# Fusing the score and output work of linear-attention head pairs into their state scan, and splitting the head normalization over the next pair

## The chip, the cores and the metric

The kernel runs on the 8 cores of one Trainium2 chip. Each core executes the same program on its own data (cores 0 to 3: four prompt sequences of 256 positions each; cores 4 to 7: one latent sample of 1024 positions each). The metric is the device time in microseconds of the slowest core. Engines are called as in the profile: PE (matrix engine; PEld its weight loads), DVE (vector), ACT (scalar, activations), POOL and SP (here they only issue transfers). Each engine executes its own queue of instructions in order and waits on semaphores.

## What is computed

Two layers of a trunk with 1024 channels. Each layer has a modulated layer norm, one input projection into three groups of token mixers, an output projection, and a SwiGLU feed-forward part. The mixers that matter here are retention (6 heads) and HGRN2 (6 heads), each run forward and backward over the positions, 64 by 64 states. Cut to what matters, retention is:

```
scores = einsum('bhid,bhjd->bhij', qc, kc) * decay
o = einsum('bhij,bhjv->bhiv', scores, vc) + einsum('bhid,bhdv->bhiv', qc * xi, S)
S = g_chunk * S + einsum('bhjd,bhjv->bhdv', kc * zeta, vc)
...
o_r = merge(_headnorm(o_fw + flip(o_bw)) * silu(rg))
```

HGRN2 has the same form with a forget gate per channel and position, and a root-mean-square norm (no mean) at the end. The final states of both directions are outputs too.

## The kernel before, in words

Everything is written by hand as a list of operations (`P.op(engine, fn, reads, writes)`). A small class turns the names read and written into semaphore waits. It never reorders: the order of the list is the order on each engine's queue. A wait of PE on PE is left out; a wait of DVE on DVE is kept.

A core holds 1024 positions, as 8 tiles `t` of 128. Heads are worked on in pairs (128 channels), 3 pairs of retention and then 3 of HGRN2 per layer, 12 pairs in all. The work of one pair is:

1. Preparation. Retention: ACT makes a swapped copy of the weights (L717), SP loads the rope table into `t32[:, 0:2]` (L720, 1 MB), PE projects q and k into `PB0` and `PB1` in four half-steps (L446, L727), DVE applies rope (L730 to L734) and then the decays (L741, L745), PE transposes k into `PT5`, DVE evacuates it (L754), v and gate are projected (L458, L446) and the gate passes Silu (L760). For pairs 0 and 1 the decay tables of the next pair follow (`ret_tables`, L688 to L701). HGRN2: gate projection (L452) and Silu (L778), v (L458, L647, L651), block copies of v (L655), q with Silu (L784), and for each direction a projection with Sigmoid (L797), Ln (L804), a scan along the positions (L807), exponentials (L818 to L822), products (L828 to L839), transposes (L673) and their evacuation by ACT (L843).
2. `gla_pair`, first loop (the scan): 8 steps, two directions each. Forward takes tile `s`, backward tile `7 - s`. PE forms `PU = k^T v` (L481 or L489) in one of two banks, DVE multiplies it with a block mask into `um` (L484 or L492), and then for each of the tile's n chunks (n=4 for HGRN2 with chunks of 32, n=1 for retention) DVE updates the state (L514) and ACT copies it as bf16 into `sbfall` (L523), which has room for all 32 states of both directions.
3. `gla_pair`, second loop: for t = 0 to 8, `scores(t)` (PE L537, DVE mask L541 into `pbuf`) and `outputs(t-1)` (PE L554 with `vh`, L563 with the states), both directions summed in one bank; ACT copies it to `oacc` in `t32[:, 0]` (L567).
4. `finish_pair`: `norm_stats` squares `oacc` (L387, and a bf16 copy L386 for retention), PE sums over each head (L390, L393) into `PB0` to `PB3`, ACT and DVE make mean and inverse deviation (L400 to L411), DVE applies them and the gate (L664 to L668). All this is issued before anything of the next pair.

The state copies, the score matmuls and the outputs use the banks `PB0` to `PB3`, `PS4` and `PU0`, `PU1`. The gate is always kept in `pool` buffer `OPB[8]`. All weights come through a ring `wring` whose loads POOL issues ahead of use.

Of the kernel before, what the change touches and what calls it, by code (L numbers as in the profile page):

```python
# [7 lines left out]
F32 = mybir.dt.float32  # L8
# [24 lines left out]
NPOOL = 30  # L33
# [126 lines left out]
def build_program(stop=None):  # L160
# [28 lines left out]
    with st:  # L189
# [18 lines left out]
        sbfall = sb("sbfall", [128, 2, 32, 128], BF16)  # L208
# [124 lines left out]
        P.op("dve", lambda e: e.memset(sbfall[:].rearrange("p a b c -> p (a b c)"), 0.0), writes=["SBA%d_%d" % (d_, t_) for d_ in range(2) for t_ in range(8)])  # L333
# [46 lines left out]
        def norm_stats(chunks, chunk_keys, ones_ap, ones_key, center, mean_t, rstd_t, tmpb_all):  # L380
# [15 lines left out]
            mean, rstd = tt(mean_t), tt(rstd_t)  # L396
            for tb in range(2):
                sl = slice(tb * 512, (tb + 1) * 512)
                if center:
                    P.op("act", lambda e, tb=tb, sl=sl: e.activation(out=mean[:, sl], in_=PB[tb][:], func=AF.Copy),  # L400
                         reads=["PB%d" % tb], writes=["T%d_%d" % (mean_t, tb)])
                    P.op("dve", lambda e, sl=sl: e.tensor_tensor(out=rstd[:, sl], in0=mean[:, sl], in1=mean[:, sl], op=ALU.mult),
                         reads=["T%d_%d" % (mean_t, tb)], writes=["T%d_%d" % (rstd_t, tb)])
                    P.op("dve", lambda e, tb=tb, sl=sl: e.tensor_tensor(out=rstd[:, sl], in0=PB[2 + tb][:], in1=rstd[:, sl], op=ALU.subtract),
                         reads=["PB%d" % (2 + tb), "T%d_%d" % (rstd_t, tb)], writes=["T%d_%d" % (rstd_t, tb)])
                    P.op("act", lambda e, sl=sl: e.activation(out=rstd[:, sl], in_=rstd[:, sl], func=AF.Ln, bias=epsc, scale=1.0),
                         reads=["T%d_%d" % (rstd_t, tb), "epsc"], writes=["T%d_%d" % (rstd_t, tb)])
                else:
                    P.op("act", lambda e, tb=tb, sl=sl: e.activation(out=rstd[:, sl], in_=PB[2 + tb][:], func=AF.Ln, bias=epsc, scale=1.0),
                         reads=["PB%d" % (2 + tb), "epsc"], writes=["T%d_%d" % (rstd_t, tb)])  # L410
                P.op("act", lambda e, sl=sl: e.activation(out=rstd[:, sl], in_=rstd[:, sl], func=AF.Exp, scale=-0.5),  # L411
                     reads=["T%d_%d" % (rstd_t, tb)], writes=["T%d_%d" % (rstd_t, tb)])
# [49 lines left out]
        def gla_pair(l, p, csz, qq, kkh, ks, masks, s0_d, os_d, mcol_off, gate_b, kind):  # L462
# [3 lines left out]
            oacc = tt(0)  # L466
            cur = {}
            um = tt(1)
            for d in range(2):
                g0 = 0 if d == 0 else G - 1  # L470
                P.op("sp", lambda e, d=d: e.dma_start(out=sst[:, d, 1, :], in_=s0_d[l, d, p]), writes=["S%d_1" % d], dma="s0_%d" % d)
                P.op("act", lambda e, d=d, g0=g0: e.activation(out=sbfall[:, d, g0, :], in_=sst[:, d, 1, :], func=AF.Copy),
                     reads=["S%d_1" % d], writes=["SBA%d_%d" % (d, g0 // n)])
                cur[d] = 1
            for s in range(8):
                for d in range(2):
                    t = s if d == 0 else 7 - s
                    hk = "_%d" % (t // 4)
                    ub = (s * 2 + d) % 2
                    if csz == 32:  # L480
                        P.op("pe", lambda e, d=d, t=t, ub=ub: e.matmul(PU[ub][:], lhsT=pool[:, ks[d], t * 128:(t + 1) * 128],  # L481
                                                                       rhs=vblk[:, t, :, :].rearrange("p a b -> p (a b)"), start=True, stop=True),
                             reads=["B%d%s" % (ks[d], hk), "vblk"], writes=["PU%d" % ub])
                        P.op("dve", lambda e, ub=ub: e.tensor_tensor(out=um[:, ub * 512:(ub + 1) * 512].rearrange("p (c v) -> p c v", c=4),  # L484
                                                                     in0=PU[ub][:].rearrange("p (c v) -> p c v", c=4),
                                                                     in1=ctab[:, C_BM:C_BM + 128].unsqueeze(1).to_broadcast([128, 4, 128]), op=ALU.mult),
                             reads=["PU%d" % ub, "ctab"], writes=["T1_%d" % ub])
                    else:
                        P.op("pe", lambda e, d=d, t=t, ub=ub: e.matmul(PU[ub][:, 0:128], lhsT=pool[:, ks[d], t * 128:(t + 1) * 128],  # L489
                                                                       rhs=vbuf[:, t, :], start=True, stop=True),  # L490
                             reads=["B%d%s" % (ks[d], hk), "vbuf"], writes=["PU%d" % ub])
                        P.op("dve", lambda e, ub=ub: e.tensor_tensor(out=um[:, ub * 512:ub * 512 + 128], in0=PU[ub][:, 0:128],  # L492
                                                                     in1=ctab[:, C_BM:C_BM + 128], op=ALU.mult),
                             reads=["PU%d" % ub, "ctab"], writes=["T1_%d" % ub])
                    order = range(n) if d == 0 else range(n - 1, -1, -1)
                    for c in order:
# [8 lines left out]
                        else:  # L505
# [15 lines left out]
                        if not last:  # L521
                            mk = C_MB if nxt_boundary else C_MB + 1
                            P.op("act", lambda e, d=d, ni=ni, gn=gn, mk=mk: e.activation(out=sbfall[:, d, gn, :], in_=sst[:, d, ni, :],  # L523
                                                                                      func=AF.Identity, scale=ctab[:, mk:mk + 1]),
                                 reads=["S%d_%d" % (d, ni), "ctab"], writes=["SBA%d_%d" % (d, gn // n)])
                        cur[d] = ni
            SCB = [[PS4, PB[3]], [PB[2], PU[0]]]
            SCK = [["PS4", "PB3"], ["PB2", "PU0"]]
            OAB, OAK = [PB[0], PB[1]], ["PB0", "PB1"]

            def scores(t):
                tsl = slice(t * 128, (t + 1) * 128)
                hk = "_%d" % (t // 4)
                par = t % 2
                for d in range(2):
                    for h in range(2):
                        P.op("pe", lambda e, d=d, h=h, par=par, tsl=tsl: e.matmul(SCB[d][par][:, h * 128:(h + 1) * 128], lhsT=pool[:, kkh[d][h], tsl],  # L537
                                                                                 rhs=pool[:, qq[d], tsl], start=True, stop=True),
                             reads=["B%d%s" % (kkh[d][h], hk), "B%d%s" % (qq[d], hk)], writes=[SCK[d][par]])
                for d in range(2):  # L540
                    P.op("dve", lambda e, d=d, par=par: e.tensor_tensor(  # L541
                            out=pbuf[:, par, 2 * d:2 * d + 2, :], in0=SCB[d][par][:, 0:256].rearrange("p (h c) -> p h c", h=2),
                            in1=ctab[:, masks[d]:masks[d] + 128].unsqueeze(1).to_broadcast([128, 2, 128]), op=ALU.mult),
                         reads=[SCK[d][par], "ctab"], writes=["pbuf%d_%d" % (par, d)])

            def outputs(t):
                tsl = slice(t * 128, (t + 1) * 128)
                hk = "_%d" % (t // 4)
                par = t % 2
                osl = OAB[par][:, 0:128]  # L550
                first = True
# [534 lines left out]
```

How the kernel before makes its waits and increments, by code:

```python
            def run_engine(e, eo):  # L102
                wm = {}
                def do_waits(deps):
                    need = {}
                    for d in deps:
                        if d[0] == "eng":
                            if d[1] == "pe" and e == "pe":
                                continue
                            k = ("eng", d[1])
                            v = count[(d[1], d[2])]
                        else:
                            k = ("dma", d[1])
                            v = 16 * d[2]
                        if v > need.get(k, 0):
                            need[k] = v
                    for k, v in need.items():
                        if wm.get(k, 0) >= v:
                            continue
                        wm[k] = v
                        s = sem_e[k[1]] if k[0] == "eng" else sem_d[k[1]]
                        eo.wait_ge(s, v)
                for o in per_eng[e]:
                    do_waits(o["deps"])
                    ins = o["fn"](eo)
                    if o["dma"] is not None:
                        ins.then_inc(sem_d[o["dma"]], 16)
                    elif o["signal"]:
                        ins.then_inc(sem_e[e], 1)
                if e == "sp":
                    do_waits(list(final_events) + [("dma", k, g) for k, g in dma_gen.items()])
```

## Time and profile before

| | |
|---|---|
| median of 2 runs | 2129.61 us (2125.45 to 2133.77) |
| the profiled execution, its own time | 2128.01 us |
| its span (slowest core, core 7) | 2126.5 us |
| spans of all cores | 2110.8 to 2126.5 us |
| PE matmul busy in the span | 1210.4 us (57%) |
| DVE busy | 1029.1 us (48%) |
| ACT busy | 812.8 us (38%) |

Times in timeline rows count from the start of the span; a row gives start, duration, engine, source line, operation, what is written from what, shapes and count, and in brackets how long the engine had been idle and what ended that. A row of busy time by stretch gives the stretch, its length, busy us and instructions of PE, PEld, DVE, ACT and POOL, the granted clock, the busy share of the transfer engines and GB/s. Granted clock (PEclk) is a share of 2.4 GHz; 0.50 is 1.2 GHz.

### The profile page before, as it was taken

The numbers are of one execution on the slowest core, as the hardware profiler recorded it, in microseconds if no ns is written. First come the engines' busy times: TensorE is split into PE (matmuls) and PEld (weight loads), VectorE is DVE, ScalarE is ACT, GpSimd is POOL, SyncE is SP. The second block draws the span as 40 slices with busy tenths as digits, with TensorE's granted clock in tenths as the row PEclk, the third lists the DMA queues.
The fourth block names the chain that finished last, engine by engine and source line by source line (L and its number), as shares of the span: only waits on it lengthen the run. The fifth ranks groups of instructions, "written<-read, shape, count | busy, mean of one in ns | idle before, by whom it ended". The sixth has DMA issues, their size and how long they took to land.

```text
span 2126.5 us, 24008 instructions; the slowest of 8 cores (2110.8 to 2126.5 us)
## 1 busy us (share of the span) xinstructions
PE 1210.4 (57%) x7058; PEld 601.0 (28%) x7058; DVE 1029.1 (48%) x1811; ACT 812.8 (38%) x1482; POOL 146.0 (7%) x158
## 2 busy tenths in 40 slices
PE   3125666525252745999923666652525274599993
PEld 2112333303030312444411343330303031244442
DVE  2050666575656575211245166657575657421125
ACT  1032433454555353111233344345454535311124
POOL 1101100000000000111010110000000000011100
PEclk9977877756575777999955777775756577799996
DMA  7955622110101111656896663211010111165641
GB/s 168 149 80 86 69 49 48 22 27 7 25 8 25 26 20 20 80 68 60 101 130 98 92 65 52 46 21 26 7 27 7 26 24 20 20 80 69 60 41 79
DMA packets 207759, 113.20 MB, mean 53 GB/s; under 512 B 105104, under 2 KB 204688, under 8 KB 206736
## 3 DMA queue, kind: packets, MB, share of 16 engines
q0 software_dynamic: 186752, 87.57, 34.2%
q1 hardware_dynamic: 20880, 24.10, 3.5%
q8 instruction: 60, 0.98, 0.2%
q14 instruction: 67, 0.55, 0.1%
HBM read 188.72 MB, written 10.49 MB: 94 GB/s over the span
## 4 chain that ended last, share of the span: by engine, by line
PE 47%; DVE 21%; issue 11%; DMA 10%; ACT 9%; DVEq 1%; ACTq 0%; POOL 0%; SPq 0%; POOLq 0%
PE PB L892 7%; PE PB L906 7%; PE PB L888 7%; DMA wring<-w_mod 6%; PE PB L446 5%; DVE sst L514 5%; DVE t L484 3%; DVE t L428 3%; PE PB L865 3%; DMA wring<-w_in 2%; PE PB L458 2%; PE PB L727 2%; PE PB L554 2%; PE PB L393 2%; PE PB L390 2%
## 5 line engine op out<-in xcount | busy, mean ns | idle before, releaser
L523 ACT ACTIVATE sbfall<-sst,ctab_sb 128x128 bf16<-128x128 f32 x456 | 180.6, 401 | 117.9 <-DVE sst L514 95.1
L514 DVE SCALAR_TENSOR_TENSOR sst<-sst,dmt,t 128x128 f32<-128x128 f32 x480 | 168.7, 351 | 74.5 <-DVE sst L514 27.2
L888 PE MATMUL PB<-pool,wring 128*128 128x512 bf16 x704 | 172.1, 384 | 45.2 <-ACT pool L432 45.2
L897 DVE TENSOR_TENSOR pool<-PB,sgtb 128x512 bf16<-128x512 f32 x88 | 60.8, 691 | 248.7 <-PE PB L892 245.6
L892 PE MATMUL PB<-pool,wring 128*128 128x512 bf16 x704 | 169.5, 384 | 0.0
L446 PE MATMUL PB<-pool,wring 128*128 128x512 bf16 x576 | 151.6, 421 | 16.2 <-DMA wring<-w_in 15.3
L906 PE MATMUL PB<-pool,wring 128*128 128x512 bf16 x704 | 152.3, 379 | 0.0
L481 PE MATMUL PU<-vblk,pool 128*128 128x512 bf16 x96 | 55.5, 591 | 164.2 <-DVE t L484 149.4
L896 ACT ACTIVATE sgtb<-PB 128x512 bf16<-128x512 f32 x88 | 52.5, 597 | 246.6 <-PE PB L888 243.5
L855 DVE SCALAR_TENSOR_TENSOR xT<-xT,t 128x512 f32<-128x512 f32 x64 | 44.3, 692 | 169.9 <-ACT t L853 169.9
L673 PE MATMUL PT<-identb,pool 128*128 128x128 bf16 x144 | 18.9, 288 | 188.9 <-DVE dmt L828 135.1
L386 ACT ACTIVATE pool<-xT 128x1024 bf16<-128x1024 f32 x64 | 66.2, 1053 | 131.2 <-PE PB L390 129.4
L853 ACT ACTIVATE t<-PB,modt 128x512 f32<-128x512 f32 x64 | 44.0, 687 | 175.8 <-PE PB L906 133.6
L888 PEld LDWEIGHTS PB<-pool,wring 128*128 128x128 bf16 x704 | 69.2, 98 | 134.7 <-issue 54.0
L390 PE MATMUL PB<-pool,onesD 128*128 128x512 bf16 x128 | 57.7, 451 | 65.6 <-ACT pool L386 63.8
L892 PEld LDWEIGHTS PB<-pool,wring 128*128 128x128 bf16 x704 | 69.6, 99 | 84.9 <-issue 3.7
L906 PEld LDWEIGHTS PB<-pool,wring 128*128 128x128 bf16 x704 | 68.9, 98 | 83.1
L446 PEld LDWEIGHTS PB<-pool,wring 128*128 128x128 bf16 x576 | 60.6, 107 | 96.9 <-issue 46.2
L582 PE MATMUL PB<-scb,wring 128*128 128x1 bf16 x768 | 23.1, 165 | 113.8 <-DMA wring<-w_mod 113.5
L430 DVE TENSOR_TENSOR t<-t 128x1024 f32<-128x1024 f32 x64 | 78.4, 1225 | 10.2 <-ACT t L411 4.3
L458 PE MATMUL PB<-wring,pool 128*128 128x128 bf16 (+1 forms) x512 | 54.5, 271 | 49.1 <-ACT pool L432 48.4
L387 DVE TENSOR_TENSOR pool<-xT 128x1024 bf16<-128x1024 f32 x64 | 76.0, 1222 | 12.4 <-PE PB L393 12.2
(161 smaller groups left out, 2122.2 us busy)
## 6 DMA issues: line engine op xcount, KB each, us to landing
wring<-w_mod POOLq DMA_DIRECT2D x24, 1024.0 KB, 17.9
wring<-w_in POOLq DMA_DIRECT2D x54, 256.0 KB, 4.6
wring<-w_gate POOLq DMA_DIRECT2D x22, 512.0 KB, 5.9
wring<-w_up POOLq DMA_DIRECT2D x22, 512.0 KB, 7.9
wring<-w_down POOLq DMA_DIRECT2D x16, 704.0 KB, 8.1
wring<-dftL POOLq DMA_DIRECT2D x8, 1024.0 KB, 13.2
t<-rope SPq DMA_DIRECT2D x6, 1024.0 KB, 4.9
t<-x SPq DMA_DIRECT2D x8, 512.0 KB, 7.6
```

Source lines behind the costliest of these rows:

```text
L386: P.op("act", lambda e, ch=ch, xb=xb: e.activation(out=xb, in_=ch, func=AF.Copy), reads=ck, writes=K2("B%d" % tmpb[0]))
L387: P.op("dve", lambda e, ch=ch, xq=xq: e.tensor_tensor(out=xq, in0=ch, in1=ch, op=ALU.mult), reads=ck, writes=K2("B%d" % tmpb[1]))
L390: P.op("pe", lambda e, tb=tb, xb=xb, ci=ci: e.matmul(PB[tb][:], lhsT=ones_ap, rhs=xb[:, tb * 512:(tb + 1) * 512], start=(ci == 0), stop=(c ...
L428: P.op("dve", lambda e, k=k, tmp=tmp: e.tensor_tensor(out=tmp, in0=xT[:, k, :], in1=mean, op=ALU.subtract), reads=XK(k) + K2("T0"), writes ...
L430: P.op("dve", lambda e, tmp=tmp: e.tensor_tensor(out=tmp, in0=tmp, in1=rstd, op=ALU.mult), reads=K2("T%d" % tq) + K2("T1"), writes=K2("T%d ...
L446: P.op("pe", lambda e, k=k: e.matmul(PB[bank][:], lhsT=wsl(ws, k * n_ + c0, k * n_ + c0 + 128), rhs=pool[:, HB[k], tb * 512:(tb + 1) * 512 ...
L458: P.op("pe", lambda e, k=k: e.matmul(out_ap, lhsT=pool[:, HB[k], t * 128:(t + 1) * 128], rhs=wsl(ws, k * n + c0, k * n + c0 + ncols), star ...
L514: P.op("dve", lambda e, d=d, si=si, ni=ni, dcol=dcol, ucol=ucol: e.scalar_tensor_tensor(out=sst[:, d, ni, :], in0=sst[:, d, si, :], scalar ...
L523: P.op("act", lambda e, d=d, ni=ni, gn=gn, mk=mk: e.activation(out=sbfall[:, d, gn, :], in_=sst[:, d, ni, :], func=AF.Identity, scale=ctab ...
L888: P.op("pe", lambda e, k=k, wsg=wsg, jj=jj, n=n, sl=sl, bg=bg: e.matmul(PB[bg][:], lhsT=wsl(wsg, k * n + jj * 128, k * n + (jj + 1) * 128) ...
L892: P.op("pe", lambda e, k=k, wsu=wsu, jj=jj, n=n, sl=sl, bu=bu: e.matmul(PB[bu][:], lhsT=wsl(wsu, k * n + jj * 128, k * n + (jj + 1) * 128) ...
L906: P.op("pe", lambda e, ws=ws, j=j, tb=tb, bank=bank: e.matmul(PB[bank][:], lhsT=wsl(ws, j * 128, (j + 1) * 128), rhs=pool[:, AB[j], tb * 5 ...
```

## The change

The two loops of `gla_pair` become one. For each step and direction the list now has: `PU`, the two score matmuls, the `um` mask, the score mask, the n state updates with their copies, then the output matmuls of the same tile and direction. Each direction has a bank for its outputs. The first direction that reaches a tile has its output copied to `oacc` by ACT; the second one's is added by DVE. States go to `sbr`, a ring of 8 slots per direction, in place of `sbfall` (and its memset at the start goes). `oacc`, mean and inverse deviation have a buffer of their own, `fbuf`. The gate alternates between two buffers from pair to pair.

`norm_stats` is split in `norm_stats_a` (squares and matmuls) and `norm_stats_b` (the rest). `finish_pair` puts three stages on a list `pending` and runs the first at once. The second and third are run at fixed points of the next pair's preparation: for retention after the weight swap and after rope, for HGRN2 after the v projection and after the q Silu. All that is pending is run before `gla_pair` and after the last pair.

```diff
+            SCB, SCK = [PS4, PB[3]], ["PS4", "PB3"]
+            OAB, OAK = [PB[0], PB[1]], ["PB0", "PB1"]
             for s in range(8):
                 for d in range(2):
                     t = s if d == 0 else 7 - s
...
+                    P.op("pe", lambda e, d=d, t=t: e.matmul(PU[d][:], lhsT=pool[:, ks[d], ...],
+                         writes=["PU%d" % d])
+                    for h in range(2):
+                        P.op("pe", ... e.matmul(SCB[d][:, h * 128:(h + 1) * 128], ...
+                             writes=[SCK[d]])
+                    P.op("dve", ... out=um[:, d * 512:(d + 1) * 512] ...
+                         reads=["PU%d" % d, "ctab"], writes=["T1_%d" % d])
+                    P.op("dve", ... out=pbuf[:, par, 2 * d:2 * d + 2, :], in0=SCB[d] ...
+                         reads=[SCK[d], "ctab"], writes=["pbuf%d_%d" % (par, d)])
                     for c in order:
...
-                            P.op("act", ... out=sbfall[:, d, gn, :], in_=sst[:, d, ni, :],
+                            P.op("act", ... out=sbr[:, d, gn % NR, :], in_=sst[:, d, ni, :],
+                    osl = OAB[d][:, 0:128]
                     for h in range(2):
+                        P.op("pe", ... e.matmul(osl, lhsT=vh[:, h, t, :], rhs=pbuf[:, par, 2 * d + h, :],
+                             reads=["vh", "pbuf%d_%d" % (par, d)], writes=[OAK[d]])
+                    for c in range(n):
+                        P.op("pe", ... e.matmul(OAB[d][:, c * csz:(c + 1) * csz], lhsT=sbr[:, d, g % NR, :], ...
+                             reads=["SBR%d_%d" % (d, g % NR), ...], writes=[OAK[d]])
+                    if t not in written:
+                        P.op("act", ... e.activation(out=oacc[:, tsl], in_=osl, func=AF.Copy)
+                        written.add(t)
+                    else:
+                        P.op("dve", ... e.tensor_tensor(out=oacc[:, tsl], in0=oacc[:, tsl], in1=osl, op=ALU.add)
-            for t in range(9):
-                if t < 8:
-                    scores(t)
-                if t >= 1:
-                    outputs(t - 1)
...
+                flush_all()
+                pending.extend([st1, st2, st3])
+                flush_one()
...
-                gate_b = OPB[8]
+                gate_b = OPB[8] if p % 2 == 0 else 30
...
-                gate_b = OPB[8]
+                gate_b = OPB[8] if p % 2 == 1 else 30
```

## Rows read from the trace of the kernel before

**Rows 1.** The page: busy us of each engine, share of the span, instructions.

```profile
PE 1210.4 (57%) x7058; PEld 601.0 (28%) x7058; DVE 1029.1 (48%) x1811; ACT 812.8 (38%) x1482; POOL 146.0 (7%) x158
```

**Rows 2.** Busy time by stretch: retention scan, its outputs, HGRN2 scan, its outputs.

```profile
240.50:251.30 10.80, 4.58 (x23) 2.17 (x22) 8.83 (x32) 6.41 (x18) 1.75 (x2) 0.50 0.79 99
251.30:259.70 8.40, 7.14 (x72) 6.10 (x72) 5.85 (x17) 2.13 (x8) 0.87 (x1) 0.70 0.75 81
...
555.50:597.66 42.16, 9.63 (x23) 2.30 (x23) 32.19 (x81) 26.29 (x71) 0.00 (x0) 0.50 0.04 12
597.66:605.85 8.19, 6.91 (x120) 5.97 (x120) 5.94 (x17) 2.40 (x9) 0.00 (x0) 0.79 0.09 24
```

**Rows 3.** Timeline of a HGRN2 scan: its start, and one turn.

```profile
554.75 0.63 PE L481 MATMUL PU<-vblk,pool 128*128 128x512 bf16 x1
...
555.49 0.69 DVE L484 TENSOR_TENSOR t<-PU,ctab_sb 128x512 f32<-128x512 f32 x1 [1.27 <-PE PU L481]
...
563.83 0.68 DVE L484 TENSOR_TENSOR t<-PU,ctab_sb 128x512 f32<-128x512 f32 x1
...
564.68 0.35 DVE L514 SCALAR_TENSOR_TENSOR sst<-sst,dmt,t 128x128 f32<-128x128 f32 x1 [0.17 <-DVE t L484]
565.13 0.40 ACT L523 ACTIVATE sbfall<-sst,ctab_sb 128x128 bf16<-128x128 f32 x1 [0.72 <-DVE sst L514]
565.21 0.35 DVE L514 SCALAR_TENSOR_TENSOR sst<-sst,dmt,t 128x128 f32<-128x128 f32 x1 [0.17 <-DVE sst L514]
...
566.52 0.68 DVE L484 TENSOR_TENSOR t<-PU,ctab_sb 128x512 f32<-128x512 f32 x1
```

**Rows 4.** Timeline of the same pair: score/output loop, its start and end.

```profile
597.66 0.42 DVE L541 TENSOR_TENSOR pbuf<-PS,ctab_sb 128x256 bf16<-128x256 f32 x1
597.99 0.74 DVE L541 TENSOR_TENSOR pbuf<-PB,ctab_sb 128x256 bf16<-128x256 f32 x2
...
598.22 0.70 PE L554 MATMUL PB<-pbuf,vh 128*128 128x128 bf16 x4 [4.55 <-DVE pbuf L541]
...
598.72 0.42 PE L563 MATMUL PB<-pool,sbfall 128*128 128x32 bf16 x8
...
605.95 1.23 DVE L387 TENSOR_TENSOR pool<-t 128x1024 bf16<-128x1024 f32 x1 [1.22 <-ACT t L567]
```

**Rows 5.** Timeline of a retention pair: first mask, last outer product, scores, end.

```profile
240.51 0.29 DVE L492 TENSOR_TENSOR t<-PU,ctab_sb 128x128 f32<-128x128 f32 x1 [3.69 <-PE PU L489]
...
249.70 0.27 PE L489 MATMUL PU<-vbuf,pool 128*128 128x128 bf16 x1 [0.46 <-DVE t L492]
...
249.75 0.42 PE L537 MATMUL PS<-pool 128*128 128x128 bf16 x2
...
259.89 1.23 DVE L387 TENSOR_TENSOR pool<-t 128x1024 bf16<-128x1024 f32 x1 [1.06 <-ACT t L567]
```

**Rows 6.** Timeline between pairs: retention 1 to 2, and into HGRN2 2.

```profile
332.80 2.19 ACT L717 ACTIVATE pool<-wring 128x1024 bf16<-128x1024 bf16 x2
...
335.13 3.41 PE L727 MATMUL PB<-pool 128*128 128x512 bf16 x8 [6.01 <-ACT pool L717]
...
338.06 0.69 DVE L730 TENSOR_TENSOR t<-PB,t 128x512 f32<-128x512 f32 x1 [2.45 <-DMA t<-rope]
...
358.55 3.26 DVE L754 TENSOR_TENSOR pool<-PT,dect 128x128 bf16<-128x128 bf16 x16
...
623.46 1.28 ACT L797 ACT_TABLE_LOAD   x1 [1.11 <-PE PB L446]
...
624.75 1.09 ACT L797 ACTIVATE t<-PB 128x512 f32<-128x512 f32 x2
```

**Rows 7.** Chain that ended last, retention 2 to HGRN2 0: start, us, what.

```profile
388.06 0.91 PE PU L458 x16
...
398.64 3.57 PE PU L458 x32
```

**Rows 8.** Groups by line: the Exp of the inverse deviation; busy, mean ns | idle.

```profile
L411 ACT ACTIVATE t<-t 128x512 f32<-128x512 f32 x40 | 25.2, 629 | 3.7
```

More of the change, by code:

```diff
@@ L460, in tm_proj_tile, with flush_one, flush_all, gla_pair @@
                      reads=[*WK(ws), "B%d_%d" % (HB[k], t // 4)], writes=[out_key])
-        def gla_pair(l, p, csz, qq, kkh, ks, masks, s0_d, os_d, mcol_off, gate_b, kind):
+        pending = []
+        def flush_one():
+            if pending:
+                pending.pop(0)()
+        def flush_all():
+            while pending:
+                pending.pop(0)()
+        def gla_pair(l, p, csz, qq, kkh, ks, masks, s0_d, os_d, dmi, kind):
             n = 128 // csz
@@ L477, in gla_pair @@
                     t = s if d == 0 else 7 - s
+                    tsl = slice(t * 128, (t + 1) * 128)
                     hk = "_%d" % (t // 4)
-                    ub = (s * 2 + d) % 2
+                    par = s % 2
                     if csz == 32:
[L481 to L487, printed above, removed]
-                    else:
[L489 to L494, printed above, removed]
@@ new lines, in gla_pair @@
+                        P.op("pe", lambda e, d=d, t=t: e.matmul(PU[d][:], lhsT=pool[:, ks[d], t * 128:(t + 1) * 128],
+                                                                rhs=vblk[:, t, :, :].rearrange("p a b -> p (a b)"), start=True, stop=True),
+                             reads=["B%d%s" % (ks[d], hk), "vblk"], writes=["PU%d" % d])
+                    else:
+                        P.op("pe", lambda e, d=d, t=t: e.matmul(PU[d][:, 0:128], lhsT=pool[:, ks[d], t * 128:(t + 1) * 128],
+                                                                rhs=vbuf[:, t, :], start=True, stop=True),
+                             reads=["B%d%s" % (ks[d], hk), "vbuf"], writes=["PU%d" % d])
@@ L526, in gla_pair @@
                         cur[d] = ni
[L527 to L535, printed above, removed]
-                    for h in range(2):
[L537 to L551, printed above, removed]
-                for d in range(2):
-                    for h in range(2):
-                        P.op("pe", lambda e, d=d, h=h, t=t, par=par, osl=osl, first=first: e.matmul(osl, lhsT=vh[:, h, t, :], rhs=pbuf[:, par, 2 * d + h, :],
-                                                                                                start=first, stop=False),
-                             reads=["vh", "pbuf%d_%d" % (par, d)], writes=[OAK[par]])
-                        first = False
-                for d in range(2):
+                    osl = OAB[d][:, 0:128]
```

113 lines of the change are left out of this document (72 added, 41 removed).

## The prediction

> **What bounds the kernel now.** I read the page first: PE is busy 57% of the span of 2126.5 us and DVE 48% [rows 1]. No engine is full over the span, so I went by stage. The change touches only the twelve head pairs (3 retention and 3 HGRN2 pairs in each of 2 layers), so I cut one pair of each kind into stretches with the view of busy time by stretch [rows 2]. A HGRN2 pair is a scan of 42.2 us, in which DVE is busy 32.2 us and PE only 9.6, and then the score/output loop of 8.2 us. A retention pair is 10.8 us and then 8.4 us; in its scan DVE is busy 8.8 us. So the scan is bound by DVE, and the score/output work stands in line behind it, although PE was nearly free while the scan ran. Both scans run at clock 0.50, the lower of the two levels (1.2 of 2.4 GHz).
>
> Then I read the timeline of one turn of the HGRN2 scan (one tile, one direction) [rows 3]. The mask product `um` starts at 563.83, the next at 566.52: 2.69 us a turn. `um` to the first state update is 0.85 us, one state update to the next 0.53 us (each waits for the one before it). ScalarE copies the state to bf16, starting 0.10 us after the update ends, 0.40 us long. What makes this turn short is what is missing: PE has only the outer product `PU`, and it issues that for the next turn as soon as `um` has read the other bank, so DVE never waits for PE or ScalarE.
>
> **The change, part by part.**
>
> *1. The fused loop.* The count of matmuls, masks and state updates stays. What changes is the order in PE's queue: `PU`, two scores, then the two products with `vh` (they wait for the masked scores `pbuf`), then n products with the states `sbr`, then `PU` of the next turn. For HGRN2 (n=4) the tile's states are made within this same turn: three of the four come from its first three updates. So the next `PU` now stands behind a matmul that waits for a ScalarE copy that waits for the third update, and the next `um` waits for that `PU`. Double buffering of `PU` no longer helps, because PE is in order. One turn as a chain, counted from the start of `PU`:
> - `PU` to `um`: 0.74 (554.75 to 555.49) [rows 3].
> - `um` to the score mask: 0.60. A mask lasts 0.42 and the next starts 0.33 later [rows 4], so independent DVE work overlaps by 0.09; `um` lasts 0.69.
> - score mask to first update: 0.33 (same rows). The mask itself is nearly free: 0.60 + 0.33 = 0.93 against 0.85 before.
> - two further updates: 2 x 0.53 = 1.05, and the third's own length, 0.35.
> - to ScalarE 0.10, the copy 0.40 [rows 3], to PE 0.14. I take 0.14 from mask end (597.66 + 0.42 = 598.08) to matmul (598.22) [rows 4], and from ScalarE's copy of the weights (332.80 + 2.19) to its matmul (335.13) [rows 6].
> - state matmuls before the next `PU`: eight take 0.42 with the tail of the last, of which about 0.05 each is issue [rows 4]. Forward only the last one waits for the last state (0.05); backward the first one does, so all four follow (0.19).
>
> Sum: 3.76 forward, 3.90 backward, 3.83 on average, 61.3 us for 16 turns. The fourth update runs under this chain. At the start ScalarE is still busy evacuating the transposes and copies the initial states, which I let cost 1.0 us once, since now a PE product waits for it. So 62.3 us stands against 605.95 - 555.49 = 50.5 us from the first `um` to the square that opens the normalization [rows 3, 4]: **+11.8 us a pair, +71 us for six**. Bounds: a granted clock of 2.4 GHz in the loop would shorten `PU` by about 0.2 us a turn (its 512 columns last 0.43 at 1.2 GHz), so +8 without the entry term; a further 0.25 us a turn for waits that I miss gives +16.
>
> *2. The same for retention (n=1).* The state that the output needs is from the turn before, so the chain is shorter: `PU` to `um` 0.29 (249.70 + 0.27 and a step) or the two score matmuls, which end 0.47 after the start of `PU` [rows 5], +0.05 to DVE; the score mask 0.42; 0.14 to PE; two `vh` products and one state product at 0.107 each, the pitch at the lower clock. That is 0.52 + 0.42 + 0.14 + 0.32 = 1.40 us. In the second half of the turns a DVE add takes the place of ScalarE's copy. It waits for this turn's outputs and is queued ahead of the next `um`: about 0.11 late for eight turns in sixteen. So 16 x 1.45 = 23.3, with 0.3 for the entry 23.6, against 259.89 - 240.51 = 19.4 [rows 5]: **+4.2 us a pair, +25 for six**. Bounds: at the higher clock the pitches halve and it is about +0.5; with 0.2 more a turn +7. In HGRN2 the same adds lie in DVE's new idle time (about 1 us before each `um`) and cost nothing; without that cover 8 x 0.29 us a pair (the length of the like product in [rows 5]).
>
> *3. Deferred normalization.* Stage 1 (square, statistics matmuls) stays where it was; stages 2 and 3 move into the next pair's preparation.
> - Retention to retention (4 times). Before, the weight swap on ScalarE (332.80) stands behind the whole statistics chain, PE waits until 335.13 and the rope table until 338.06 [rows 6]. Now the swap comes first, the rope transfer needs only the scan's tile, and PE's second projection waits for ScalarE's copy of the second mean out of `PB1`: about 4 us earlier. But stage 3, three full-width DVE products (1.23 us each as in [rows 4], 1.3 with the wait between), is queued ahead of the operand products. After pair 0 the decay tables cover most of it (net -2.7 with 1 us exposed). In the third pair DVE's last product, 358.55 + 3.26 = 361.81, is what PE waits for, so all 3.9 is exposed: net -0.8.
> - Retention to HGRN2 (twice). The gate buffer now alternates, so the gate's Silu needn't wait for the last product on the old gate. PE had done its half of `vbuf` at 388.97, and the second half began only at 398.64 [rows 7]: some 8 us. Much is given back: stage 2 with its two DVE round trips (about 8 us with the loads, by the durations in [rows 3, 4, 6, 8]: two PSUM copies, four DVE products, two Ln, two Exp, two loads, partly overlapping) now stands on ScalarE's queue between `vh` and the q Silu. Net -3.
> - HGRN2 to HGRN2 (4 times). There PE's gate projection was the limit and the statistics lay beside it, for nothing. Now ScalarE runs Ln, Exp, Ln, Exp (4 x 0.63 = 2.5 us [rows 8]) between `vh` and the q Silu, with two more table loads of 1.28 us, ahead of the sigmoid that began loading at 623.46 [rows 6]. PE's projections leave that queue about 3 us to spare of the 5.1 (2.5 + 2 x 1.28): +1.9 each, rounded down for the overlap. Stage 3 on DVE lies in its wait for the sigmoid.
> - After the last pair all is flushed at once, as before.
>
> Sum per layer: -2.7 - 0.8 - 3 + 3.8 = -2.7, **-5 us in all**. Bounds: -25 if the loads and stage 2 are covered everywhere, +10 if nothing of the earlier starts lasts.
>
> The table load lasts 1.28 us in the row, and the next activation (624.75) starts 0.01 after it ends [rows 6]. The Trainium skill (ScalarE: Activation LUTs, What ACT_TABLE_LOAD costs) gives the same load and adds a drain of about 1.38 us to each switch. By it the twelve added loads would cost 32 us rather than 15 of ScalarE's time; the trace shows no such gap behind them, so I leave it out.
>
> *4. The rest.* The removed memset of the big state buffer lies at the very start, where PE waits for weights; the ring `sbr` of 8 slots is reused two turns later, when its readers are long done. Both at nothing; were the memset exposed, it would give back a few us once, inside the range.
>
> Total: +71 + 25 - 5 = **+91 us**. The profiled execution took 2128.0 us (1.5 more than its span); the median of the runs is 2129.6. So 2219 for the profiled one and 2220 for the median.
>
> **Rivals.**
>
> *A. The overlap works (faster).* For it: the two loops have different bounds, and PE and ScalarE have room in the scan [rows 2]. If PE's output matmuls never kept the next `PU` back, the HGRN2 loop would cost one turn of 2.69 + 0.08 us sixteen times, 44.3 instead of 50.5, and the retention loop about 16 x 0.66 (its scan's pitch, 10.8/16) + 16 x 0.33 for the masks, 15.8 instead of 19.4. That is -6.2 and -3.6 a pair, -59 in all, with part 3 about -64: 2066 us. Against it: the order in which the loop hands work to PE, and that three states of the tile are made in the same turn. It would decide only if the outputs were issued a turn later. The rule of the Trainium skill (Perfetto Trace Analysis, Optimization Strategy) that interleaving regimes with different busiest engines may help speaks for this rival; it leaves out what an in-order queue does to the interleaving. Chance 4%.
>
> *B. The chain is there, but is paid for.* PE is now fed in every turn, the clock is granted at 2.4 GHz in the loops, and the deferral gives its best: 6 x 8 + 6 x 0.5 - 25 = +26: 2156. For it: the clock rose within the dense score/output loop (mean 0.79 [rows 2]). Against: PE would be busy some 1.6 us of 3.8, far less than there. The Trainium skill says the same in its way (TensorE: Matmul & The Clock Gate, HAM oscillation): idle stretches between bursts keep the array at the lower level. Chance 10%.
>
> *C. The serial turn is worse than its sum.* Each of the waits costs a semaphore step that the old loop hid, the adds aren't covered, and the projections after a loop start cold: 6 x 16 + 6 x 7 + 10 = +148: 2278. Chance 11%.
>
> **How the numbers follow.** The forecast (likeliest, 75%) is 2220 us. The range for 8 in 10 goes from 2168 (the low bounds of parts 1 and 2 with half of B's gain in the transitions, +38) to 2265 (between forecast and C). A measurement of this kernel tells about 2%, some 43 us, from no change. Faster by over 2%: rival A, 4%. Within 2%: rival B and the low edge, 9%. Slower by over 2%: 87%.
>
> **What would show each step.** In the changed profile: a turn of the HGRN2 loop of about 3.8 us instead of 2.69 and of the retention loop about 1.4; `PU` on PE released not by `um` but standing behind output matmuls whose releaser is ScalarE's state copy; DVE idle about 1 us before each `um`, put down to PE; masks and adds spread through the loop, and no separate loop behind it; twelve more table loads; PE's second retention projection some 4 us earlier after a pair. The prediction is wrong if `um` follows `um` in under 3 us, if the clock in the loops reads 1.0, or if the transitions move by more than 25 us in all.

## The result, and the profile after

The changed kernel takes 2210.04 us (median of 11 runs, 2204.86 to 2329.76), the kernel before 2128.31 us on the same chip (10 runs, 2125.02 to 2152.65). The ratio is 1.0367, 95% interval 1.0337 to 1.0396: 3.7% slower. The forecast was 2220 us, range 2168 to 2265. Some executions are some per cent longer because the cores of one die, or of both, run at a lower granted clock; they are left out of every ratio and of the medians of the experiments, and e5's row in the table below is of a core on the undisturbed die of such an execution. The span of the profiled execution is 2206.2 us, on core 4; all rows below but the first are of core 7 (span 2204.3), since those of before are.

The page's line of busy times, which answers to [rows 1]. It is of core 4, whose trace holds 104 matmul records fewer than core 7's (x6954 for x7058), so PE's figure can't be compared with that of before:

```profile
PE 1240.4 (56%) x6954; PEld 605.8 (27%) x7058; DVE 1039.8 (47%) x1906; ACT 822.9 (37%) x1490; POOL 146.3 (7%) x158
```

DVE and ACT are each busy 10 us longer, in a span 80 us longer. For DVE it is the 96 adds (27.6 us), less the memset that went (6.9 us) and some closer packing; for ACT it is eight more table loads, 56 where there were 48. So the new time is waiting, not work. The view of busy time by stretch, with the columns of [rows 2], shows where: the first retention loop, then stretches of the first and second HGRN2 loop (those loops go from 452.54 to 512.37 and from 572.15 to 632.37; the first stretch runs 5.6 us past its loop, the second starts 2.9 us into its own).

```profile
241.17:266.00 24.83, 12.56 (x94) 8.65 (x93) 15.95 (x56) 8.46 (x26) 3.50 (x4) 0.50 0.54 63
458.90:518.00 59.10, 24.66 (x141) 10.81 (x142) 36.75 (x95) 24.45 (x64) 0.00 (x0) 0.50 0.04 12
575.00:633.00 58.00, 21.98 (x138) 9.95 (x138) 37.97 (x100) 26.26 (x70) 0.00 (x0) 0.50 0.03 10
```

In the old scan DVE was busy 32.2 of 42.2 us; now it is busy 38.0 of 58.0, at the same clock of 0.50. Of the twelve fused loops ten read 0.50, and the two of the third retention pairs 0.54. The timeline of one HGRN2 turn, which answers to [rows 3] (from two windows that meet at 462.9):

```profile
459.84 0.59 PE L502 MATMUL PU<-vblk,pool 128*128 128x512 bf16 x1
...
460.53 0.69 DVE L514 TENSOR_TENSOR t<-PU,ctab_sb 128x512 f32<-128x512 f32 x1 [0.92 <-PE PS L510]
461.14 0.41 DVE L522 TENSOR_TENSOR pbuf<-PS,ctab_sb 128x256 bf16<-128x256 f32 x1
461.47 0.34 DVE L545 SCALAR_TENSOR_TENSOR sst<-sst,dmt,t 128x128 f32<-128x128 f32 x1
...
461.70 0.37 PE L560 MATMUL PB<-pbuf,vh 128*128 128x128 bf16 x2 [1.06 <-DVE pbuf L522]
...
461.99 0.35 DVE L545 SCALAR_TENSOR_TENSOR sst<-sst,dmt,t 128x128 f32<-128x128 f32 x1 [0.17 <-DVE sst L545]
...
462.51 0.35 DVE L545 SCALAR_TENSOR_TENSOR sst<-sst,dmt,t 128x128 f32<-128x128 f32 x1 [0.17 <-DVE sst L545]
...
462.96 0.40 ACT L554 ACTIVATE sbr<-sst,ctab_sb 128x128 bf16<-128x128 f32 x1
...
463.50 0.18 PE L566 MATMUL PB<-pool,sbr 128*128 128x32 bf16 x1 [0.34 <-ACT sbr L554]
...
463.53 0.59 PE L502 MATMUL PU<-vblk,pool 128*128 128x512 bf16 x1
...
464.22 0.69 DVE L514 TENSOR_TENSOR t<-PU,ctab_sb 128x512 f32<-128x512 f32 x1 [0.84 <-PE PB L510]
```

Read it as a chain: `PU` 459.84, mask 460.53, third update 462.51, its copy 462.96 to 463.36, the last state matmul 463.50, and 0.03 later the next `PU`. That `PU` waits for nothing of its own (the row has no bracket); it stood in line. The turn is 3.69 us, where [rows 3] had 2.69; over all six loops a turn is 3.74 us on average, where it was 2.65. The groups by line say the same over the whole span (busy, mean ns | idle before, releasers):

```profile
L566 PE MATMUL PB<-pool,sbr 128*128 128x32 bf16 (+1 forms) x480 | 80.2, 215 | 118.5 <-ACT sbr L554 110.8 <-ACT sbr L492 6.4
L560 PE MATMUL PB<-pbuf,vh 128*128 128x128 bf16 x384 | 71.2, 288 | 175.9 <-DVE pbuf L522 160.9 <-DVE sst L545 15.0
L514 DVE TENSOR_TENSOR t<-PU,ctab_sb 128x512 f32<-128x512 f32 x96 | 66.4, 691 | 60.4 <-PE PS L510 30.2 <-PE PB L510 25.0
```

PE stands 294 us before output matmuls, and DVE 60 us before the HGRN2 masks, where it stood 9 us before the change.

The timeline of a retention turn, in the loop that answers to [rows 5]:

```profile
241.17 0.29 DVE L519 TENSOR_TENSOR t<-PU,ctab_sb 128x128 f32<-128x128 f32 x1 [5.01 <-PE PS L510]
...
241.38 0.42 DVE L522 TENSOR_TENSOR pbuf<-PS,ctab_sb 128x256 bf16<-128x256 f32 x1
...
241.95 0.37 PE L560 MATMUL PB<-pbuf,vh 128*128 128x128 bf16 x2 [0.68 <-DVE pbuf L522]
...
242.23 0.31 PE L506 MATMUL PU<-vbuf,pool 128*128 128x128 bf16 x1
...
242.65 0.29 DVE L519 TENSOR_TENSOR t<-PU,ctab_sb 128x128 f32<-128x128 f32 x1 [0.58 <-PE PB L510]
```

1.48 us from mask to mask, with PE waiting for the score mask and DVE for PE in turn.

All runs are compared by one table, made from timeline rows of DVE on core 7: a pair goes from its first mask to the square L387, a gap from that square to the next pair's first mask (us, means over the two layers, and for pairs over the three of a layer). "Sum" is 2 x (3 retention + 3 HGRN2 pairs + the five gaps), less that of before. Pairs of one kernel differ by up to 1.2 us among themselves.

| kernel | ret. pair | HGRN2 pair | ret 0-1 | ret 1-2 | ret-HGRN2 | HG 0-1 | HG 1-2 | sum |
|---|---|---|---|---|---|---|---|---|
| before | 19.84 | 51.07 | 43.6 | 38.4 | 64.2 | 56.6 | 55.9 | 0 |
| after | 24.77 | 59.97 | 37.3 | 36.2 | 63.8 | 59.9 | 59.8 | +79 |
| e1 | 15.21 | 45.63 | 37.3 | 36.2 | 65.3 | 59.3 | 59.7 | -62 |
| e2 | 23.95 | 51.84 | 38.0 | 36.0 | 63.6 | 58.6 | 57.8 | +20 |
| e3 | 24.64 | 59.97 | 43.1 | 38.2 | 60.5 | 56.0 | 55.9 | +72 |
| e4 | 24.57 | 60.06 | 37.3 | 36.1 | 64.2 | 59.4 | 59.5 | +78 |
| e5 | 25.02 | 60.04 | 37.3 | 36.3 | 61.6 | 56.0 | 56.1 | +62 |
| e6 | 14.79 | 36.54 | 37.2 | 35.9 | 61.0 | 55.6 | 55.7 | -144 |
| e7 | 15.27 | 45.78 | 37.5 | 36.2 | 60.7 | 56.2 | 56.3 | -83 |
| e8 | 16.49 | 38.12 | 43.6 | 38.7 | 64.0 | 57.2 | 57.5 | -93 |

For the changed kernel +79 stands against 77.8 between the two spans of core 7: the table holds the whole difference. Pairs cost +83, gaps give back 4. For other kernels the span of core 7 differs from the sum by 2 to 15 us, which lie ahead of the first pair, between the layers and behind the last pair.

### The profile page after: what moved, and what is told of

The parts are those of the page before. It is cut to its first block, busy times and chain, and to the rows that moved or that the text cites. A ratio compares the mean times of both kernels' runs of the same rounds, so it can differ in the third digit from the quotient of the medians.

```text
span 2206.2 us, 23897 instructions; the slowest of 8 cores (2191.2 to 2206.2 us)
## 1 busy us (share of the span) xinstructions
PE 1240.4 (56%) x6954; PEld 605.8 (27%) x7058; DVE 1039.8 (47%) x1906; ACT 822.9 (37%) x1490; POOL 146.3 (7%) x158
## 4 chain that ended last, share of the span: by engine, by line
PE 45%; DVE 21%; issue 12%; ACT 10%; DMA 10%; DVEq 1%; ACTq 0%; another core or an unknown queue 0%; POOL 0%; SPq 0%; POOLq 0%
PE PB L908 7%; PE PB L922 7%; PE PB L904 7%; DMA wring<-w_mod 5%; PE PB L452 5%; DVE sst L545 4%; ACT sbr L554 3%; DVE t L434 3%; PE PB L881 3%; DMA wring<-w_in 2%; DVE pbuf L522 2%; PE PB L737 2%; PE PB L393 2%; PE PU L502 2%; PE PB L560 2%
## 5 line engine op out<-in xcount | busy, mean ns | idle before, releaser
L554 ACT ACTIVATE sbr<-sst,ctab_sb 128x128 bf16<-128x128 f32 x456 | 180.8, 401 | 258.1 <-DVE sst L545 235.8
L560 PE MATMUL PB<-pbuf,vh 128*128 128x128 bf16 x384 | 71.2, 288 | 176.0 <-DVE pbuf L522 161.1
L566 PE MATMUL PB<-pool,sbr 128*128 128x32 bf16 (+1 forms) x480 | 80.1, 215 | 118.5 <-ACT sbr L554 110.9
L912 ACT ACTIVATE sgtb<-PB 128x512 bf16<-128x512 f32 x88 | 52.6, 597 | 246.9 <-PE PB L904 240.5
L514 DVE TENSOR_TENSOR t<-PU,ctab_sb 128x512 f32<-128x512 f32 x96 | 66.4, 692 | 60.3 <-PE PS L510 30.2
L390 PE MATMUL PB<-pool,onesD 128*128 128x512 bf16 x122 | 54.2, 444 | 60.0 <-ACT pool L386 59.8
L560 PEld LDWEIGHTS PB<-pbuf,vh 128*128 128x128 bf16 x384 | 26.3, 105 | 221.2 <-issue 221.2
```

Of the source, the lines that this page charges most:

```text
L514: P.op("dve", lambda e, d=d: e.tensor_tensor(out=um[:, d * 512:(d + 1) * 512].rearrange("p (c v) -> p c v", c=4), in0=PU[d][:].rearrange(" ...
L560: P.op("pe", lambda e, d=d, h=h, t=t, par=par, osl=osl: e.matmul(osl, lhsT=vh[:, h, t, :], rhs=pbuf[:, par, 2 * d + h, :], start=(h == 0), ...
L566: P.op("pe", lambda e, d=d, g=g, c=c, csl=csl: e.matmul(OAB[d][:, c * csz:(c + 1) * csz], lhsT=sbr[:, d, g % NR, :], rhs=pool[:, qq[d], cs ...
```

## The experiments

**e1: outputs one turn later.** Same instructions, same buffers, same deferral; only the place in the list of the output matmuls changes, and with it that of the copy or add behind them. If the cause is PE's queue order, this must make the change a gain.

```diff
+            turns = [(s, d) for s in range(8) for d in range(2)]
+            for k, (s, d) in enumerate(turns):
+                f_pu(s, d)
+                f_sc(s, d)
+                f_mask(s, d)
+                f_scan(s, d)
+                if k > 0:
+                    f_out(*turns[k - 1])
+            f_out(*turns[-1])
```

> Same work as the changed kernel; only the output matmuls (and their copy or add) of a turn are listed one turn later, behind the PU and scores of the next turn. Queue theory (the loss is PE's in-order queue: the next PU stands behind outputs that wait for this turn's states): DVE paces the turn again, HGRN2 turn 3.65 -> about 2.9 us and pair 60.0 -> 47.5, retention turn 1.52 -> 0.9 and pair 24.8 -> 16.5; 6 x 12.5 + 6 x 8.3 = 125 us off, about 2085 us. Rival 1 (the loss is the DVE and ACT work moved into the turn: masks, adds, copies): the work is unchanged, so over 2190 us. Rival 2 (the deferral is the loss): unchanged too, over 2190 us.

2059.22 us (4 runs), 0.9684 of before, interval 0.967 to 0.9699: the way was forecast and the gain was larger, by 26 us, since the pairs came to 45.6 and 15.2 us instead of 47.5 and 16.5. Its timeline, from mask to mask over one whole turn:

```profile
427.62 0.69 DVE L525 TENSOR_TENSOR t<-PU,ctab_sb 128x512 f32<-128x512 f32 x1 [0.19 <-PE PB L515]
...
430.25 0.68 DVE L525 TENSOR_TENSOR t<-PU,ctab_sb 128x512 f32<-128x512 f32 x1
```

and the group of that line:

```profile
L525 DVE TENSOR_TENSOR t<-PU,ctab_sb 128x512 f32<-128x512 f32 x96 | 65.7, 684 | 8.8 <-PE PS L515 7.6 <-PE PB L515 1.1
```

2.63 us in this turn (2.72 on average in the first half of a loop, 2.87 in the second, where DVE has the adds), and DVE's wait before the mask falls from 60.4 to 8.8 us. The gaps are those of the changed kernel within 2 us in all. Of the 151 us between the two kernels the pairs make 143; the rest lies outside the table. That settles the cause: not the fusion, but where the outputs stand in it. The edit moves DVE's add along with PE's matmuls; e4 shows that in the changed kernel the add costs next to nothing, so it is PE's order that counts there. In the retention loops the granted clock changed too, to between 0.50 and 0.84, but that isn't the cause: the one at 0.50 (1213.80 to 1229.15) took 15.35 us, the one at 0.84 (292.70 to 307.67) 14.97.

**e2: only `PU` ahead.** The outputs stay in their own turn, but the next turn's `PU` is listed ahead of them.

```diff
+            f_pu(*turns[0])
             for k, (s, d) in enumerate(turns):
-                f_pu(s, d)
...
-                if k > 0:
-                    f_out(*turns[k - 1])
-            f_out(*turns[-1])
+                if k < 15:
+                    f_pu(*turns[k + 1])
+                f_out(s, d)
```

> Only the PU matmul of the next turn is moved ahead of this turn's outputs; its scores stay behind them. Queue theory: um no longer waits, but the score mask still does, and it stands ahead of the state updates on DVE: the chain from the last output matmul to the score mask is 0.5 us instead of 1.3, so the HGRN2 turn is 2.9 to 3.0 us and the pair 48 us; retention, whose chain went through the score mask already, stays near it: turn 1.43, pair 23 to 24 us. About 2130 us. Rival 1 (work in the turn): 2200 us and both turns as in the changed kernel.

2151.52 us (one run), 21 more than expected. Retention came out as expected, the HGRN2 pair at 51.8 instead of 48. The masks of one loop, first and second half, show why:

```profile
453.79 0.68 DVE L525 TENSOR_TENSOR t<-PU,ctab_sb 128x512 f32<-128x512 f32 x1
456.55 0.68 DVE L525 TENSOR_TENSOR t<-PU,ctab_sb 128x512 f32<-128x512 f32 x1
...
482.91 0.68 DVE L525 TENSOR_TENSOR t<-PU,ctab_sb 128x512 f32<-128x512 f32 x1
486.47 0.68 DVE L525 TENSOR_TENSOR t<-PU,ctab_sb 128x512 f32<-128x512 f32 x1
```

and the group of the add, which DVE does only in the second half:

```profile
L598 DVE TENSOR_TENSOR fbuf<-fbuf,PB 128x128 f32<-128x128 f32 x96 | 27.6, 287 | 48.5 <-PE PB L515 21.7 <-PE PS L515 18.7 <-PE PB L589 6.1
```

2.76 us a turn, then 3.56 (on average 2.92 and 3.53). Freed of one serial link, the turn finds the next: DVE's add waits for this turn's outputs with the next mask queued behind it (48.5 us idle). I had costed the add as covered; it is so in the changed kernel (e4) and no longer here.

**e3: the fused loop without deferral.**

```diff
                 pending.extend([st1, st2, st3])
-                flush_one()
+                flush_all()
```

> The fused loop alone: all three stages of the normalization are issued at once, as before the change. From the gaps between pairs (retention to retention 4 to 6.8 us shorter after the change, into HGRN2 about the same, HGRN2 to HGRN2 3.5 longer) the deferral is worth about 4 us of gain in all: 2214 us, gaps between pairs back at 43.5, 38.5, 64, 57, 56. Rival 2 (the deferral is a good part of the loss): under 2180 us.

2198.36 and 2198.81 us, 11 below the changed kernel, where I had expected 4 above it: the deferral doesn't gain a few us, it costs some. The table's sums give 7 of the 11. In the table, deferral gains 5.8 and 2.0 in the two gaps into a retention pair and loses 3.3, 3.9 and 3.9 in the three into a HGRN2 pair. The gap from retention to HGRN2 is 3.7 shorter than before the change (64.2 to 60.5) even so. In the old trace the gate's Silu waits 2.86 us for the last product on the old gate (its table load at 395.63, released by DVE L668); in e3 that load starts 0.02 us after the Exp before it and ahead of the product. So the alternating gate buffer accounts for most of the 3.7.

**e4: no add on DVE.** The second direction's outputs are copied over the first's by ACT; the sum of the two directions is left out.

```diff
-                        P.op("dve", lambda e, osl=osl, tsl=tsl: e.tensor_tensor(out=oacc[:, tsl], in0=oacc[:, tsl], in1=osl, op=ALU.add),
+                        P.op("act", lambda e, osl=osl, tsl=tsl: e.activation(out=oacc[:, tsl], in_=osl, func=AF.Copy),
```

> The kernel leaves out the sum of the two directions: the second direction's outputs are copied over the first's by ACT instead of added by DVE. Queue theory: the adds lie in DVE's idle time in HGRN2 (nothing) and cost about 0.1 us in 8 turns of 16 in retention: 24.8 -> 24.1 a pair, 5 us in all, 2205 us. Rival 1: all 96 adds are paid at 0.29 us, 28 us, 2182 us.

2206.78 us (one run), HGRN2 pair 60.06, retention pair 24.57. The adds cost nothing in HGRN2, as predicted, and 0.2 us a retention pair where I had some 0.9; 0.2 is less than the same loop differs from kernel to kernel (24.64 in e3, 25.02 in e5).

**e5: deferral only into retention pairs.**

```diff
                 pending.extend([st1, st2, st3])
                 flush_one()
+                if not (kind == "ret" and mc_idx < 4):
+                    flush_all()
```

> The changed kernel with the deferral kept only where a retention pair follows a retention pair; after the third retention pair and after every HGRN2 pair all three stages are issued at once. If ScalarE's queue (two more table loads and Ln, Exp ahead of the q Silu) is what lengthens the gaps into HGRN2 pairs, these fall from 63.5, 59.8 and 59.9 to those of the kernel without deferral (60.5, 55.9, 55.9), and the retention gaps stay at 37.1 and 36.4: 2 x 10.8 = 22 us less than the changed kernel, 2188 us. Rival: the gaps are long because of the fused loop before them (states copied late, clock low): no change, 2210 us.

2189.2 us (median of four of the six runs), 1.0291 of before, interval 1.0274 to 1.0309: 20 us below the changed kernel, and 17 by the table. The gaps are 37.3 and 36.3 into retention pairs, as with the deferral, and 61.6, 56.0 and 56.1 into HGRN2 pairs, as without it but for 1.1 in the first. The good of the deferral is all in the retention gaps, and its harm all in the others.

**e6: outputs one step later, updates of the two directions alternated, deferral as in e5.** In e1 the turn is bound by DVE's updates, each waiting for the one before. The two directions are independent, so their updates can be listed in turn.

```diff
+            for s in range(8):
+                for d in range(2):
+                    f_pu(s, d)
+                    f_sc(s, d)
+                for d in range(2):
+                    f_mask(s, d)
+                if s > 0:
+                    for d in range(2):
+                        f_out(s - 1, d)
+                for ci in range(n):
+                    for d in range(2):
+                        f_scan(s, d, ci)
+            for d in range(2):
+                f_out(7, d)
```

> Outputs one step later (both directions of a step behind the next step's PU and scores), and the state updates of the two directions alternated, so that no update stands right behind the one it needs; deferral as in e5. Each update then costs its 0.27 us pitch instead of 0.53. If DVE's queue is what is left: a HGRN2 step of two directions is 2 x 0.93 for masks + 8 x 0.27 + adds 0.4 in half the steps = 4.2 us, pair 35 us instead of 60.0 in the changed kernel and 51.1 before; retention pair about 15.5. Total about 1980 us. Rival: ScalarE's eight copies a step (0.40 long) or the latency of update and copy bound it: a step over 5 us, pair over 42, total over 2025.

1980.03 us (4 runs, 1978.3 to 1982.16), 0.9311 of before, interval 0.9297 to 0.9324. It computes all that the kernel before does and is the best version of this study. That the number is the expected one is in part luck: the HGRN2 pair took 1.5 us more than I had, the retention pair 0.7 less. One step (two turns) in its timeline:

```profile
416.86 0.69 DVE L525 TENSOR_TENSOR t<-PU,ctab_sb 128x512 f32<-128x512 f32 x1
...
418.72 2.18 DVE L562 SCALAR_TENSOR_TENSOR sst<-sst,dmt,t 128x128 f32<-128x128 f32 x8
...
419.16 2.45 ACT L571 ACTIVATE sbr<-sst,ctab_sb 128x128 bf16<-128x128 f32 x8 [1.20 <-DVE sst L562]
...
420.82 0.69 DVE L525 TENSOR_TENSOR t<-PU,ctab_sb 128x512 f32<-128x512 f32 x1
```

and the first HGRN2 loop in the view of busy time by stretch:

```profile
410.80:447.00 36.20, 21.56 (x142) 12.35 (x141) 33.60 (x105) 22.46 (x79) 0.00 (x0) 0.50 0.05 14
```

Eight updates in 2.18 us, 3.96 us a step, against 2 x 3.7 in the changed kernel. DVE is busy 33.6 of 36.2 us: the loop is now at what DVE has to do.

**e7: e1 with the deferral of e5.** Its edits are those of both.

> Outputs one turn later as in e1, with the deferral only into retention pairs as in e5. The two should add: 2059 - 22 = 2037 us, HGRN2 pair 45.6, gaps 37, 36, 60.5, 56, 56. If the gaps' gain is taken back by the loop (rival), 2050 or more.

2042.92 us (the median of 2040.77, 2042.92 and 2067.8, and the last makes the interval wide), 0.9641 of before, interval 0.9577 to 0.9706: 16 below e1, where 20 lie between e5 and the changed kernel. In the table e7 lies 21 below e1; I had expected 22. So the two parts add, and the loops take nothing back (45.78 for 45.63, 15.27 for 15.21). e6 less e7 is -61 us by the table. e6 differs from e7 in the alternation and also in grouping masks and outputs by step, and no run parts the two.

**e8: the kernel before, only the updates alternated.**

```diff
+                for ci in range(n):
+                    for d in range(2):
...
-                    for c in order:
+                        for c in [order[ci]]:
```

> The kernel before with only the order of the state updates changed: in each scan step the masks of both directions are made first, and then the updates of the two directions alternate. Outputs stay in a loop of their own, nothing is deferred. My theory: the scan of the kernel before is bound by the chain of dependent VectorE updates (0.53 us from one to the next); alternated, they start at the engine's pitch of about 0.3 us. An HGRN2 step is then 2 x 0.6 + 8 x 0.28 = 3.4 us where it is 5.4, the scan 28 us, the pair 51 -> 36 us; a retention step 2 x 0.2 + 2 x 0.28 = 0.95 where it is 1.33, the pair 19.8 -> 17 us. Sum: 2127 - 6 x 14.5 - 6 x 3 = 2022 us, so that most of what the kernel with later outputs, alternated updates and retention deferral gained would be the alternation and the fused loop would be worth under 30 us on top. Rival: ScalarE's copies (0.40 us each, eight a step) or the matmuls bound the scan once VectorE is free, HGRN2 pair over 42 us, total over 2055 us; then the fused loop and the alternation need each other.

2029.24 us (4 runs), 0.9535 of before, interval 0.9518 to 0.9553. Two steps of its scan:

```profile
439.49 1.28 DVE L484 TENSOR_TENSOR t<-PU,ctab_sb 128x512 f32<-128x512 f32 x2
440.69 2.18 DVE L519 SCALAR_TENSOR_TENSOR sst<-sst,dmt,t 128x128 f32<-128x128 f32 x8
442.78 1.28 DVE L484 TENSOR_TENSOR t<-PU,ctab_sb 128x512 f32<-128x512 f32 x2
```

3.29 us a step (3.4 expected), and in the steady scan neither ScalarE nor PE is in the way. The HGRN2 pair is 38.1 where I had 36, largely by its start: the second mask, at 436.78, waits 2.44 us for a PE matmul which itself waits for ScalarE to evacuate the transposes. So a reordering of one loop is worth 99 us by itself. Over it the whole of e6 gains 49 us more: 20 in the pairs (6 x 1.7 and 6 x 1.6) and 31 in the gaps, by the table. So once DVE's chain is broken, fusing the loops in the right order is worth some 20 us.

Not tried: the kernel before with the deferral alone. What the deferral is worth beside the old loops no run shows.

## Why the prediction was right

*What bounds the kernel.* "Bound by DVE" was true of the scan and incomplete. Of the 5.4 us of a step some 2 were dependent updates standing apart: 0.53 us from one to the next in [rows 3], with 0.17 idle ahead of each and no overlap with the one before, against 0.26 in e8, eight times a step. e8 removes just this: 5.38 us become 3.29.

*Step 1, the HGRN2 turn.* Right in its mechanism, link by link. From the turn shown above: `PU` to `um` 0.69 (0.74 predicted), `um` to score mask 0.61 (0.60), to the first update 0.33 (0.33), two more updates 1.04 (1.05), the third's own length 0.35, to ScalarE 0.10, copy 0.40, to PE 0.14, next `PU` 0.03 (0.05): 3.69 against 3.76. Backward the four state matmuls delay `PU` by 0.10 (467.13 to 467.23), not 0.19, and the turn is 3.70, not 3.90. The entry cost about 0.7 us and not 1.0: the first turn of a loop is 4.36 (452.54 to 456.90). So the pair came to 59.97, not 62.3. The pair of before had been read from one loop, 50.5; the mean of six is 51.07. In all +53, where the step said +71: this is the term that was over-sized, by some 18 us: about 14 by the new loop, about 3 by the old.

*Step 2, retention.* 24.77 against 23.6, +4.9 a pair and +30 in all, where the step said +25. The turn is 1.48 in the first half (1.40 predicted) and 1.55 in the second (masks 254.83 and 256.38). The mis-sized link is the first: I had 0.52 from `PU` to the score mask, by the score matmuls; the rows have 0.63, since `um` starts 0.42 behind `PU` and the score mask is queued another 0.21 behind `um`.

*Step 3, deferral.* The sum was right (-4 against -5), its parts were not, so that the sum was luck. Retention 0 to 1 gained 6.3, not 2.7, and 1 to 2 gained 2.2, not 0.8. I had let PE's second projection make everything 4 us earlier, and that projection is indeed 3.9 earlier (from the square, 11.3 us at 271.19 before and 7.4 at 273.54 now). But DVE had also waited 1.94 us for the rope table before its first rope product, at 273.62, and that wait is gone. The last rope product of the preparation tells the whole. Before, and after the square at 259.89:

```profile
287.10 0.69 DVE L734 TENSOR_TENSOR t<-t 128x512 f32<-128x512 f32 x1
```

and in the changed kernel, after the square at 266.16, with stage 3 behind it:

```profile
287.15 0.69 DVE L744 TENSOR_TENSOR t<-t 128x512 f32<-128x512 f32 x1
287.76 1.22 DVE L672 TENSOR_TENSOR fbuf<-fbuf 128x1024 f32<-128x1024 f32 x1
...
289.08 1.22 DVE L673 TENSOR_TENSOR fbuf<-fbuf 128x1024 f32<-128x1024 f32 x1
...
290.41 1.23 DVE L674 TENSOR_TENSOR pool<-fbuf,pool 128x1024 bf16<-128x1024 f32 x1
...
291.56 1.22 DVE L752 TENSOR_TENSOR pool<-t,dect 128x1024 bf16<-128x1024 f32 x1
```

27.2 against 21.0 us: 6.2 earlier. Stage 3 then takes 3.8 (287.76 to 291.56). If it is covered whole between pairs 0 and 1, 6.2 is left; if it is exposed between 1 and 2, 2.4 is left. Both agree with the gaps. Into HGRN2 0 the gate buffer gave 3.7 rather than 8, and the deferral took 3.3 rather than 5. I had twelve more table loads; there are eight, all between HGRN2 pairs, and none is added from retention to HGRN2. From HGRN2 to HGRN2 the cost was +3.3 and +3.9 us, not +1.9. In the kernel before, ScalarE waits twice for PE ahead of the Sigmoid in the gap into HGRN2 2, 0.88 us here and 1.11 in [rows 6]:

```profile
621.75 0.60 ACT L784 ACTIVATE t<-PB 128x512 f32<-128x512 f32 x1 [0.88 <-PE PB L446]
```

and in the changed kernel its queue in the same gap is:

```profile
647.20 1.28 ACT L411 ACT_TABLE_LOAD   x1
648.49 0.69 ACT L411 ACTIVATE fbuf<-PB,misc 128x512 f32<-128x512 f32 x1
...
649.32 3.61 PE L452 MATMUL PB<-pool,wring 128*128 128x512 bf16 x16 [0.88 <-ACT fbuf L411]
...
651.22 1.28 ACT L797 ACT_TABLE_LOAD   x1
...
652.51 1.09 ACT L797 ACTIVATE t<-PB 128x512 f32<-128x512 f32 x2
...
653.61 1.28 ACT L811 ACT_TABLE_LOAD   x1
```

I had found the queue of 5.1 us (here 647.20 to 652.51, 5.3), and believed 3 of it spare. Only the two waits were, 2.0 us: that leaves 3.3. From the square L387 to the Sigmoid's load it was 17.5 us before and is 21.2 now, 3.7 more. The third row shows something else that I had not seen: the statistics stay in the banks that PE's next projection needs, so PE too waits for the deferred Ln (0.88 here). It costs nothing in this gap, since ScalarE waits for nothing from 647.20 on to the Sigmoid. In both kernels, an activation follows each load (48 and 56 of them) within 0.01 to 0.02 us; of the drain that the Trainium skill gives for a switch (ScalarE: Activation LUTs, What ACT_TABLE_LOAD costs) neither kernel shows anything.

*The rivals.* A, the overlap, needed "outputs issued a turn later", and e1 is just that: 2059 us, where the rival's price was 2066. It was no cause of this change, but its condition was stated rightly. The rule beside it, that interleaving stages with different busiest engines may help (the Trainium skill, Perfetto Trace Analysis, Optimization Strategy), holds in e1 and fails in the changed kernel, with the same instructions: the order inside an engine's queue decides. B fell with the clock, 0.50 to 0.54 in all loops. C's extra waits, 0.25 us a turn, weren't there: the HGRN2 turn came out 0.07 under its sum and the retention turn 0.1 over.

*The rest.* The memset that went had taken DVE 6.9 us, and it was worth nothing, as forecast: the first mask comes at 241.2 us, where it came at 240.5. Errors of -18, +5 and +1 make the table's +79 out of the forecast +91. The medians lie 82 apart and not 79, and the baseline came out 1.3 lower than the one I added to; so 2220 stands against 2210. That the total came within 10 us owes something to luck, as the errors have opposite signs, but the HGRN2 loop alone, with its right mechanism, is +53 of the +82.

## What to carry to other kernels

When a stage's consumers are folded into the loop that produces its operands, list them one turn later, behind the next turn's independent first instruction on every engine: the same instructions took 3.7% more in their own turn and 3.2% less one turn later. Before giving a busy engine's idle neighbours more work, look at whether it waits for itself: a row released by its own engine and line is a dependent chain, and a second independent chain listed alternately fills it, here for 4.7% by an edit of order alone. Judge a deferral gap by gap, by what the next stage's queue and banks have to spare; of the five places of this one two were worth keeping.

## What the runs showed of the hardware

An update that depends on the one before it starts 0.52 us after it (0.17 behind its end); alternated with an independent one, the same instruction is started every 0.26 us (eight in 2.18, the last 0.35 long), before the one ahead has ended. ScalarE's copies of 0.40 us likewise go out every 0.29 (eight in 2.45). And with PE busy 21.6 of 36.2 us in e6's loop, the granted clock stayed at 0.50, as with 9.6 of 42.2 in [rows 2]: more matmul work in the loop didn't raise it there. In e6's retention loops, with PE busy 11.3 to 12.0 of 15 us, it read 0.61 to 0.73, where the changed kernel's read 0.50 to 0.54 with PE busy 12.2 to 12.6 of 25 us.
